# Two banks for transposes and two for the delta rule, rotation in four Pool operations, and new order tables

### What is the reference?

```python
def _rotary(x):
    ...
    x1, x2 = x[..., 0::2], x[..., 1::2]
    return jnp.stack([x1 * cos - x2 * sin, x1 * sin + x2 * cos], axis=-1).reshape(x.shape)

# the gated delta rule, in chunks of 64 tokens
    kk = jnp.einsum('bhnid,bhnjd->bhnij', kc, kc)
    a_mat = jnp.where(strict, bc[..., :, None] * kk * decay, 0.0) + jnp.eye(C, dtype=jnp.float32)
    ...
    def step(state, inp):
        u_c, w_c, q_c, k_c, a_c, gl = inp
        v_new = u_c - jnp.einsum('bhcd,bhde->bhce', w_c, state)
        o_c = jnp.einsum('bhcd,bhde->bhce', q_c, state) + jnp.einsum('bhij,bhje->bhie', a_c, v_new)
        state = state * jnp.exp(gl)[..., None, None] + jnp.einsum('bhcd,bhce->bhde', k_c, v_new)
        return state, o_c

# sparse attention: scores against 1,024 keys and a window of 384, per pair of heads
    s_w = jnp.einsum('bnqghd,bnkgd->bnghqk', qb, kwin).astype(jnp.float32) * scale
```

### What was edited?

PSUM has eight banks here: acc 2, bank_a 2, bank_d 3, bank_t 1. One bank moves from `bank_d` to `bank_t`. The eight multiplications of a key rotation (128 x 128 elements each) become four (128 x 256), with a table operand that covers two tiles. The vs group on ScalarE waits for the count of `acc_free` before it adds to it. All five order tables are new; the number of projection pieces and of other entries is the same.

```diff
-NACC, NA, ND = 2, 2, 3
+NACC, NA, ND, NTB = 2, 2, 2, 2
...
 PE_ORDER = """
-    warm p16 turn.0.0 p4 turn.0.1 p5 turn.0.2 p4 turn.0.3 p9 knT.0.0 p1 knT.0.1 p1 knT.0.2 p1 knT.0.3 p2 Dc.0 E.0 p1 G.0
...
-    knT.1.2 p1 knT.1.3 p2 Dc.1 E.4 p1 G.4 turn.1.4 p3 turn.1.5 E.5 p1 G.5 p2 turn.1.6 p2 E.6 turn.1.7 p1 G.6 p1 E.7 p1 G.7 p1
-    E.8 KS.4 p8 nh.0 p2 RS.1.1 RkT.1 p4 nh.1 p18 RS.1.0 RkT.0 p4 Z.4.0 Z.5.0 vwT U.4.0 W.4.0 Z.6.0 U.5.0 W.5.0 Z.7.0 U.6.0 p1
-    W.6.0 Z.4.1 U.7.0 W.7.0 Z.5.1 U.4.1 Z.6.1 U.5.1 V.4 Z.7.1 U.6.1 p1 S.4 U.7.1 p3 KS.5 p3 V.5 p2 S.5 p3 KS.6 p3 V.6 nkv p1 S.6
-    p2 qT p1 KS.7 nqT V.7 p3 ncs.0 p1 qnT p1 qdT AT ncs.1 p1 RqT ns2.0.2 p1 RS2 p1 ncT.0 ncT.1 p4 O p5 RO ns2.0.0 p4 ns2.0.1 p1
...
+    warm p17 turn.0.0 p3 turn.0.1 p5 turn.0.2 p4 turn.0.3 p9 knT.0.0 knT.0.1 p1 knT.0.2 knT.0.3 p1 turn.0.4 p2 Dc.0 E.0 p1 G.0
...
+    turn.1.4 p4 turn.1.5 p5 knT.1.0 p3 knT.1.1 knT.1.2 p1 knT.1.3 turn.1.6 p1 G.4 turn.1.7 p1 E.5 p1 G.5 p1 E.6 p1 G.6 p1 E.7
+    nh.0 G.7 p1 E.8 KS.4 p2 nh.1 p2 RS.1.1 RkT.1 p26 RS.1.0 RkT.0 p1 vwT p2 Z.4.0 Z.5.0 p1 U.4.0 W.4.0 Z.6.0 U.5.0 W.5.0 Z.7.0
+    p2 U.6.0 W.6.0 Z.4.1 p1 U.4.1 U.7.0 p1 V.4 W.7.0 Z.5.1 S.4 Z.6.1 U.5.1 Z.7.1 p1 KS.5 U.6.1 p2 V.5 U.7.1 p1 S.5 p3 KS.6 p2
+    V.6 nkv p1 S.6 p3 qT nqT p3 ncs.0 p1 KS.7 qnT qdT RqT ncs.1 V.7 RS2 AT ncT.0 ncT.1 RO p7 O p6 oT.0 p1 ns2.0.2 p3 ns2.0.1 p4
...
-        bank_t = ctx.enter_context(nc.psum_tensor("bank_t", [P, HS], F32))
+        bank_t = ctx.enter_context(nc.psum_tensor("bank_t", [P, NTB, HS], F32))
...
+        def t_bank(ev):
+            return bank_t[:, T_AT[ev] % NTB]
...
-                            for j in range(2):
-                                t = HT * ev[1] + 2 * ev[3] + j
-                                src = rot_raw[:, j].rearrange("p (h e n) -> p h e n", h=2, e=2)[:, :, e]
-                                ins = pool.tensor_tensor(rot_tmp[:, n, 2 * j:2 * j + 2], src,
-                                                         cos_sin[:, t:t + 1, f].broadcast_to([P, 2, P // 2]), ALU.mult)
+                            t = HT * ev[1] + 2 * ev[3]
+                            src = rot_raw[:].rearrange("p j (h e n) -> p j h e n", h=2, e=2)[:, :, :, e]
+                            table = cos_sin[:, t:t + 2, f].rearrange("p (j o) n -> p j o n", o=1).broadcast_to([P, 2, 2, P // 2])
+                            ins = pool.tensor_tensor(rot_tmp[:, n].rearrange("p (j h) n -> p j h n", j=2), src, table, ALU.mult)
...
             def take_t(ev):
                 n = T_AT[ev]
-                if n:
-                    pe.wait_ge(t_free_dve if to_dve(T_ORDER[n - 1]) else t_free_act, T_FREED[n - 1])
-                return bank_t
+                if n >= NTB:
+                    pe.wait_ge(t_free_dve if to_dve(T_ORDER[n - NTB]) else t_free_act, T_FREED[n - NTB])
+                return t_bank(ev)
...
                 if name == "vs":
+                    act.wait_ge(acc_free, g)
                     act.wait_ge(vs_ready, HT * half + what + 1)
                     act.sem_inc(acc_free, 1)
                     return
```

More of the change, by code:

```diff
@@ L153 @@
 PE_ORDER = """
-    warm p16 turn.0.0 p4 turn.0.1 p5 turn.0.2 p4 turn.0.3 p9 knT.0.0 p1 knT.0.1 p1 knT.0.2 p1 knT.0.3 p2 Dc.0 E.0 p1 G.0
-    turn.0.4 p3 E.1 p1 G.1 turn.0.5 E.2 p1 G.2 p2 E.3 p1 turn.0.6 G.3 p4 turn.0.7 p21 RS.0.0 p9 RS.0.1 p3 Z.0.0 Z.1.0 U.0.0
-    W.0.0 Z.2.0 U.1.0 W.1.0 Z.3.0 U.2.0 W.2.0 Z.0.1 U.3.0 W.3.0 Z.1.1 U.0.1 Z.2.1 U.1.1 V.0 Z.3.1 U.2.1 S.0 U.3.1 p1 KS.1 p2 V.1
-    p1 S.1 p2 KS.2 p2 V.2 p1 S.2 p2 KS.3 p4 V.3 p2 S.3 turn.1.0 p1 turn.1.1 p3 turn.1.2 p3 turn.1.3 p9 knT.1.0 p1 knT.1.1 p1
@@ new lines @@
+    p1 turn.0.5 E.1 p1 G.1 p1 E.2 p1 G.2 p1 E.3 p1 G.3 p2 turn.0.6 p5 turn.0.7 p17 RS.0.0 p12 RS.0.1 p5 Z.0.0 Z.1.0 p1 U.0.0
+    W.0.0 Z.2.0 U.1.0 W.1.0 Z.3.0 U.2.0 W.2.0 Z.0.1 p1 U.3.0 W.3.0 Z.1.1 p1 U.1.1 U.0.1 Z.2.1 Z.3.1 p1 V.0 U.2.1 U.3.1 p1 S.0 p2
+    KS.1 p3 V.1 p1 S.1 p3 KS.2 p2 V.2 p1 S.2 p2 KS.3 p2 V.3 p2 S.3 turn.1.0 turn.1.1 p3 turn.1.2 p4 turn.1.3 p4 Dc.1 E.4 p2
+    turn.1.4 p4 turn.1.5 p5 knT.1.0 p3 knT.1.1 knT.1.2 p1 knT.1.3 turn.1.6 p1 G.4 turn.1.7 p1 E.5 p1 G.5 p1 E.6 p1 G.6 p1 E.7
@@ new lines @@
+    nh.0 G.7 p1 E.8 KS.4 p2 nh.1 p2 RS.1.1 RkT.1 p26 RS.1.0 RkT.0 p1 vwT p2 Z.4.0 Z.5.0 p1 U.4.0 W.4.0 Z.6.0 U.5.0 W.5.0 Z.7.0
+    p2 U.6.0 W.6.0 Z.4.1 p1 U.4.1 U.7.0 p1 V.4 W.7.0 Z.5.1 S.4 Z.6.1 U.5.1 Z.7.1 p1 KS.5 U.6.1 p2 V.5 U.7.1 p1 S.5 p3 KS.6 p2
+    V.6 nkv p1 S.6 p3 qT nqT p3 ncs.0 p1 KS.7 qnT qdT RqT ncs.1 V.7 RS2 AT ncT.0 ncT.1 RO p7 O p6 oT.0 p1 ns2.0.2 p3 ns2.0.1 p4
+    ns2.0.0 p2 ns2.1.2 p1 npT.0.0 ns2.1.1 npT.0.1 p1 ns2.1.0 npT.0.2 npT.1.0 p1 npT.1.1 npT.1.2 p1 ns2.2.0 p2 ns2.2.1 p5 npT.2.0
@@ L166 @@
+    p1 npT.2.1 npT.2.2 p2 npT.3.0 ns2.2.2 p2 npT.3.1 oT.1 npT.3.2 no2.0 ns2.3.0 no2.1 ns2.3.2 npT.4.0 npT.4.1 p1 npT.4.2 ns2.3.1
+    npT.5.0 npT.5.1 p1 npT.5.2 noT.0 p2 npT.6.0 noT.1 p1 npT.6.1 npT.6.2 p1 no2.2 npT.7.0 p1 npT.7.1 noT.2 npT.7.2 p1 no2.3 p1
+    noT.3 p2 oT.2 p7 mT.0 mT.1 p8
 """
@@ L169 @@
     split.0.0 xs.0.0.0 xs.0.0.1 split.0.1 xs.0.1.0 xs.0.1.1 xs.0.2.0 xs.0.2.1 xs.0.3.0 xs.0.3.1 split.1.0 split.1.1 p2 split.2.0
-    p1 split.2.1 silu.0.0 p1 turn.0.0 silu.0.1 p1 turn.0.1 split.3.0 split.3.1 silu.0.2 p1 turn.0.2 split.4.0 p1 silu.0.3 p1
-    split.4.1 turn.0.3 p1 kstd.0 p2 split.5.0 split.5.1 prepB.0 knT.0.0 knT.0.1 p1 knT.0.2 knT.0.3 split.6.0 Dc.0 split.6.1 E.0
-    silu.0.4 p1 split.7.0 silu.0.5 split.7.1 E.1 p1 E.2 silu.0.6 E.3 p1 split.8.0 silu.0.7 split.8.1 p3 split.9.0 split.9.1 p2
@@ L173 @@
[L173 to L188, removed]
+    p1 split.2.1 silu.0.0 p1 turn.0.0 silu.0.1 split.3.0 p1 turn.0.1 split.3.1 silu.0.2 p1 turn.0.2 split.4.0 p1 silu.0.3 p1
@@ new lines @@
+    split.4.1 turn.0.3 p1 kstd.0 p2 split.5.0 split.5.1 prepB.0 knT.0.0 knT.0.1 knT.0.2 knT.0.3 silu.0.4 p1 split.6.0 split.6.1
+    Dc.0 E.0 silu.0.5 p1 E.1 E.2 split.7.0 split.7.1 p1 E.3 silu.0.6 p1 silu.0.7 split.8.0 p1 split.8.1 p1 split.9.0 p1
+    split.9.1 p1 split.10.0 p1 split.10.1 p1 split.11.0 split.11.1 p1 xs.1.0.0 p1 xs.1.1.0 xs.1.2.0 xs.1.3.0 p1 Z.0.0 Z.1.0
+    Z.2.0 Z.3.0 Z.0.1 p1 Z.1.1 Z.2.1 Z.3.1 split.12.0 split.12.1 V.0 p1 silu.1.0 p1 V.1 silu.1.1 split.13.0 split.13.1 p1 V.2 p2
@@ new lines @@
+    split.14.0 V.3 split.14.1 p1 turn.1.0 turn.1.1 silu.1.2 p2 turn.1.2 split.15.0 prepB.1 silu.1.3 split.15.1 p1 turn.1.3 p1
+    Dc.1 E.4 split.16.0 silu.1.4 split.16.1 p1 silu.1.5 kstd.1 p1 split.17.0 knT.1.0 split.17.1 p1 silu.1.6 knT.1.1 knT.1.2
+    silu.1.7 knT.1.3 p1 E.5 split.18.0 split.18.1 E.6 p1 E.7 nh.0 E.8 p1 nh.1 split.19.0 split.19.1 RkT.1 p2 split.20.0 p1
+    split.20.1 p1 split.21.0 split.21.1 p1 split.22.0 split.22.1 p2 RkT.0 vwT Z.4.0 Z.5.0 p1 split.23.0 Z.6.0 split.23.1 Z.7.0
@@ new lines @@
+    own_split.0 own_split.1 Z.4.1 p1 V.4 Z.5.1 Z.6.1 Z.7.1 own_split.2 own_split.3 V.5 p2 V.6 own_split.4 own_split.5 qsilu p1
+    own_split.6 own_split.7 qT own_split.8 nqT p1 own_split.10 qstd own_split.12 qnT qdT own_split.14 RqT V.7 ncexp ncT.0 ncT.1
+    p1 own_split.16 own_split.18 p1 own_split.20 own_split.22 ROstd p1 own_split.24 oT.0 own_split.26 O p1 own_split.28
+    own_split.30 p1 own_split.32 nexp.0 p1 nexp.1 own_split.34 npT.0.0 npT.0.1 ps own_split.36 npT.0.2 npT.1.0 own_split.37
@@ new lines @@
+    nexp.2 p1 nexp.3 own_split.38 own_split.39 own_split.40 own_split.41 own_split.42 p1 own_split.43 own_split.44 npT.1.1
+    own_split.45 npT.1.2 npT.2.0 own_split.46 p1 npT.2.1 own_split.47 own_split.48 own_split.49 npT.2.2 own_split.50 npT.3.0
+    npT.3.1 oT.1 npT.3.2 own_split.51 nexp.4 nexp.5 no2.0 own_split.52 no2.1 own_split.54 npT.4.0 npT.4.1 npT.4.2 npT.5.0
+    npT.5.1 nexp.6 nexp.7 npT.5.2 npT.6.0 own_split.56 npT.6.1 npT.6.2 own_split.57 own_split.59 no2.2 npT.7.0 npT.7.1 npT.7.2
@@ L189 @@
+    p1 own_split.61 no2.3 own_split.62 oT.2 own_split.63 own_split.64 p1 own_split.65 own_split.66 own_split.67 own_split.68
+    mT.0 own_split.69 own_split.70 mT.1 own_split.71 own_split.72 own_split.73
 """
@@ L192 @@
     start split.0.0 xs.0.0.0 xs.0.0.1 split.0.1 xs.0.1.0 xs.0.1.1 xs.0.2.0 xs.0.2.1 xs.0.3.0 xs.0.3.1 split.1.0 split.1.1
[L193 to L213, removed]
+    split.2.0 conv.0.0 split.2.1 conv.0.1 split.3.0 conv.0.2 split.3.1 conv.0.3 vsum.0.0 vsum.0.1 split.4.0 split.4.1 vsum.0.2
@@ new lines @@
+    knorm.0 vsum.0.3 knorm2.0 prepA.0 conv.0.4 split.5.0 prepC.0 split.5.1 conv.0.5 split.6.0 G.0 split.6.1 turn.0.4 G.1
+    turn.0.5 prepD.0 split.7.0 G.2 conv.0.6 G.3 split.7.1 turn.0.6 conv.0.7 turn.0.7 split.8.0 split.8.1 subst.0.0 subst.0.1
+    subst.0.2 rot.0.0.0 split.9.0 split.9.1 subst.0.3 rot.0.0.1 subst.0.4 subst.0.5 split.10.0 split.10.1 rot.0.1.0 subst.0.6
+    subst.0.7 split.11.0 split.11.1 xs.1.0.0 rot.0.1.1 xs.1.1.0 RS.0.0 RS.0.1 xs.1.2.0 xs.1.3.0 U.0.0 W.0.0 U.1.0 W.1.0 U.2.0
@@ new lines @@
+    W.2.0 U.3.0 W.3.0 U.1.1 U.0.1 split.12.0 U.2.1 U.3.1 split.12.1 S.0 conv.1.0 KS.1 conv.1.1 S.1 split.13.0 split.13.1 KS.2
```

(55 more changed lines are left out.)

6 lines of the change are left out of this document (3 added, 3 removed).

### What did one profiled run look like?

One profiled execution on the slowest core, in us unless ns is written; L12 is line 12 of the kernel. 1 busy time (PEld: TensorE's weight loads), 2 busy tenths in 40 slices (PEclk: granted clock), 3 DMA queues, 4 the chain that ended last, 5 costly groups with the idle time before them and its releaser, 6 DMA issues.

```text
span 558.3 us, 8513 instructions; the slowest of 8 cores (549.8 to 558.3 us)
## 1 busy us (share of the span) xinstructions
PE 518.5 (93%) x3263; PEld 430.6 (77%) x3263; DVE 391.4 (70%) x749; ACT 267.9 (48%) x392; POOL 83.4 (15%) x103
## 2 busy tenths in 40 slices
...
GB/s 201 124 305 99 77 82 70 95 133 115 192 128 2 76 74 66 89 76 72 26 144 194 114 123 132 124 76 265 258 236 237 245 291 141 228 198 159 301 258 38
DMA packets 47640, 81.80 MB, mean 147 GB/s; under 512 B 26992, under 2 KB 28016, under 8 KB 47216
## 3 DMA queue, kind: packets, MB, share of 16 engines
...
## 4 chain that ended last, share of the span: by engine, by line
PE 68%; DVE 11%; DMA 9%; ACT 7%; issue 3%; SPq 1%; DVEq 0%; ACTq 0%
PE acc L749 14%; PE acc L751 13%; PE acc L750 13%; DMA w_raw_sb<-units 5%; PE acc L832 4%; DVE w_both_sb L1360 2%; DVE mg_sb L1382 2%; ACT w_both_sb L1180 2%; PE bank_t L772 2%; PE bank_d L1046 2%; PE bank_a L1052 2%; PE bank_a L1061 2%; PE acc L816 1%; PE bank_a L898 1%; PE bank_d L980 1%
## 5 line engine op out<-in xcount | busy, mean ns | idle before, releaser
L1360 DVE TENSOR_TENSOR w_both_sb<-w_raw_sb,w_both_sb 128x1024 fp32r<-128x1024 f32 x79 | 97.2, 1247 | 45.0 <-ACT w_both_sb L1180 43.8
L1180 ACT ACTIVATE w_both_sb<-w_raw_sb 128x1024 fp32r<-128x1024 f32 x79 | 82.2, 1054 | 50.6 <-DMA w_raw_sb<-units 41.7
L749 PE MATMUL acc<-w_both_sb,x_hi_sb 128*128 128x256 f32 (+1 forms) x294 | 93.3, 317 | 7.1 <-DVE x_lo_sb L1351 4.1
L749 PE MATMUL acc<-x_hi_sb,w_both_sb 128*128 128x512 f32 (+2 forms) x224 | 89.5, 400 | 0.0
L751 PE MATMUL acc<-w_both_sb,x_lo_sb 128*128 128x256 f32 (+1 forms) x294 | 89.1, 303 | 0.0
L750 PE MATMUL acc<-w_both_sb,x_hi_sb 128*128 128x256 f32 (+1 forms) x294 | 89.1, 303 | 0.0
L751 PE MATMUL acc<-x_hi_sb,w_both_sb 128*128 128x512 f32 (+2 forms) x224 | 83.5, 373 | 0.0
L750 PE MATMUL acc<-x_lo_sb,w_both_sb 128*128 128x512 f32 (+2 forms) x224 | 83.4, 372 | 0.0
L749 PEld LDWEIGHTS acc<-w_both_sb,x_hi_sb 128*128 128x128 f32 x294 | 58.0, 197 | 13.3 <-issue 7.4
L750 PEld LDWEIGHTS acc<-w_both_sb,x_hi_sb 128*128 128x128 f32 x294 | 58.1, 198 | 2.2 <-issue 1.2
L751 PEld LDWEIGHTS acc<-w_both_sb,x_lo_sb 128*128 128x128 f32 x294 | 58.0, 197 | 1.7
...
## 6 DMA issues: line engine op xcount, KB each, us to landing
...
```

Source lines behind the costliest of these rows:

```text
L749: mm(dst, left_hi, right_hi, start=first, stop=False, skip_group_check=True)
L1180: act.activation(w_h, w_r, ACT.Copy).then_inc(w_hi_done, 1)
L1360: dve.tensor_tensor(w_l, w_r, w_h.bitcast(F32), ALU.subtract).then_inc(w_split, 1)
```

### What were the times without the change?

| | before |
|---|---|
| time, median of 3 runs | 560.4 us (558.57 to 570.99) |
| profiled execution: its time | 560.15 us |
| profiled execution: span of the slowest core | 558.3 us (cores 549.8 to 558.3) |
| PE busy | 518.5 us (93%) |
| PEld busy | 430.6 us (77%) |
| DVE busy | 391.4 us (70%) |
| ACT busy | 267.9 us (48%) |
| POOL busy | 83.4 us (15%) |
| granted TensorE clock of that core | 0.981 |

### What was predicted before the run?

TensorE, busy 93% of the span, was taken as the bound, with gains only in its idle time, about 40 us. Sum: 560.4 - 6 (transposes) - 2.5 (rotation) + 2.5 (lost bank) = 554.4, say 554 us; range 546 to 562 us.

### Faster or slower?

The edit cost 2.1% of the run time.

The changed kernel took 573.26 us (median of 5 runs, 568.03 to 599.54) against 560.4 us. The ratio leaves out the runs in a slower state of the chip (599.54 us here, 570.99 and 570.35 us of the kernel before); it is 1.0211, with a 95% interval of 1.017 to 1.0251. So the changed kernel is slower, by 11.8 us at that ratio; whether by more than 2%, the interval leaves open. The profile after is of the fastest of the five runs.

The account below looks back on a forecast made before the run.

Parts of the forecast that it names:

- the new order puts more projection pieces between these matmuls: Delta rule, retention and scores: more projection work between their matmuls, given as the reason to count only 2.5 us lost.
- The transposes, -6 us: Transposes: a second bank ends waits for copies, 10.7 us together; 6 us counted, as several also need their input soon after.
- The bank taken away, +2.5 us: Delta rule, retention and scores lose a bank; score banks wait for two 685 ns VectorE passes; 2.5 us loss counted.
- the other side: Twelve score pairs each hold TensorE up to 1.4 us, 16 us in all, about 568 us; over 2% slower: chance 0.06.
- The rotation, -2.5 us: Key rotation on Pool before a state matmul: 4.7 to 2.9 us each, up to 3.5 us off two; 2.5 us counted.

### Why was the prediction wrong?

The prediction gave 554 us, in a range of 546 to 562 us, with a gain of 6 us at the transposes, 2.5 us at the rotation and a loss of 2.5 us by the bank taken from the delta rule and the scores. Measured were 573.26 us against 560.4 us (ratio 1.0211).

**The step that failed** is that the new order was taken for something that only helps: "the new order puts more projection pieces between these matmuls". Its lists were read for the distances on TensorE, not for what ScalarE and VectorE have ahead of each input that TensorE waits for. In the second half the new list of ScalarE does the gate's sigmoid and exponential, with three table loads of 1.28 us, ahead of the fourth SiLU, whose data were ready at 222.6 us and which began at 229.5. TensorE waited 4.6 us for that SiLU and more behind it, and its clock then fell to the 1.2 GHz level: the mean granted clock, 0.986 before as the median of the cores, was 0.977. **This is the main cause, as far as it was taken apart.** With the lists changed at this place alone (ScalarE does the SiLU and the weight splits ahead of the gate, VectorE the splits and a convolution ahead of the gate's polynomial, TensorE the gate's matmuls six pieces later), the kernel took 565.35 us in place of 573.26 (ratio to before 1.0121 in place of 1.0211), the clock was back at 0.985, and the median core at 554.0 us in place of 562.2 (553.1 before). Which of the three lists matters most is not shown.

The prediction also looked for time only where TensorE stands idle. Its sum has no term for the clock, and the time at the 1.2 GHz level, in which TensorE counts as busy though it works at half speed, rose from 18 to 28 us (medians of the cores), while TensorE's idle time rose by 3.3 us.

That a stretch of little work is followed by one at half clock agrees with the Trainium skill, "TensorE: Matmul & The Clock Gate", section "What's actually happening", which says that "the default state is throttled, and activity releases the throttle". In this stage the records of the changed kernel have 6.8 us at 1.2 GHz near 230 us on six cores and 3.4 us on the other two, and seven cores have 3.4 us more near 245; before the change, one core had 3.4 us there.

**The transposes, -6 us.** The prediction took 10.7 us of waits for copies out of the one bank and counted 6 us of gain. The rows were misread: 4.6 of the 10.7 us name line 1186, which is the SiLU that makes the input, not the copy that empties the bank. A second bank can't help there: with the old order and two banks that wait is still the longest, 7.0 us on the core profiled. The 3.5 and 2.6 us of real waits for copies are gone in that kernel; in the changed one 2.9 us of the 3.5 are still there. And they were worth nothing by the time the scores come: with the new banks and the old order the last delta-rule step before them started at 383.1 us, against 383.2.

**The bank taken away, +2.5 us.** The prediction let the scores and the delta rule lose 2.5 us by the third bank. The price was mis-sized for the old order and close for the new one. With the new banks and rotation and the old tables (two score passes moved ahead in VectorE's list) the kernel took 573.04 us against 559.24 in the same series (ratio 1.024). The loss lies in the part with the scores, where TensorE waited 5.5, 3.0 and 1.3 us for a bank. That is the mechanism that the prediction named for the other side, with 568 us for it. But the changed kernel has no such wait, so its 573 us are not that case. With the old tables up to the last delta-rule steps and the new ones behind them, in which the scores come later, the loss was 3 us (562.1 against 559.04 us).

**The rotation, -2.5 us.** A rotation fell from 4.7 to 3.6 us by the means (896 ns for each of four operations, not 731; the median was 740, the longest 1722), and none of it was seen at the end. The wait that it was to shorten grew from 4.5 to 7.6 us. Before the change VectorE did wait for Pool there, and then combined slowly, with Pool already at its next product (334.88 to 337.54 us):

```profile
334.95 1.47 DVE L1552 TENSOR_TENSOR rows_sb<-rot_tmp_sb 128x256 f32<-128x256 f32 x1 [2.83 <-POOL rot_tmp_sb L692]
```

After the change the timelines of Pool, ScalarE and VectorE on the slowest core are:

```profile
337.29 2.81 POOL L695 TENSOR_TENSOR rot_tmp_sb<-rot_raw_sb,cos_sin_sb 128x256 f32<-128x256 f32 x4 [28.88 <-DVE rows_sb L1556]
```

```profile
344.34 1.06 ACT L1183 ACTIVATE w_both_sb<-w_raw_sb 128x1024 fp32r<-128x1024 f32 x1 [12.28 <-DMA w_raw_sb<-units]
```

```profile
345.43 1.23 DVE L1363 TENSOR_TENSOR w_both_sb<-w_raw_sb,w_both_sb 128x1024 fp32r<-128x1024 f32 x1 [7.97 <-ACT w_both_sb L1183]
346.57 0.42 DVE L1555 TENSOR_TENSOR rows_sb<-rot_tmp_sb 128x256 f32<-128x256 f32 x1
346.90 0.42 DVE L1556 TENSOR_TENSOR rows_sb<-rot_tmp_sb 128x256 f32<-128x256 f32 x1
```

Pool was done at 340.1 us. VectorE had a weight split ahead of the combining operations in its new list, and the DMA for it landed only at 344.3, so it stood still for 7.97 us, over the last 5.3 of them with the rotation's data ready. No kernel was run with these two entries exchanged, so this share is read from the trace and not shown by an experiment.

**What stays open.** The change of the lists around the gate took away 0.9 of the 2.1 points by the ratios, and 8 of 9 us by the median core. The new order behind the last delta-rule steps, with the new banks, holds 0.7 points. The rest, about half a point, shows on the slowest cores and was not taken apart.
